# Weighing and summing the two expert rows of a token on TensorE instead of VectorE, with a buffer for every tile's rows

## The chip, the cores and the metric

The kernel runs on one core of a Trainium2 chip. The metric is device time in microseconds (us) of one execution; the time before is the median of three runs. TensorE (PE in the profile) multiplies matrices, VectorE (DVE), ScalarE (ACT) and GpSimd (POOL) work element by element, and SyncE (SP) issues DMAs. Each engine runs its own instruction stream in order and waits on semaphores.

## What is computed

One step of a one-layer encoder over 1024 prompt frames and 64 sample frames: norm, projection, two kinds of attention, output projection with a residual, then a mixture of experts, a second residual and a last norm. The change touches only what follows the experts. Cut to that:

```python
gate = jnp.sum(jax.nn.one_hot(e_idx, N_EXPERTS) * w_top[..., None], axis=1)   # two experts per token
hid = jax.nn.silu(a) * u * gate[..., None]
moe = jnp.einsum('sef,efd->sd', hid, w_down)
xp = xp + moe
y_prompt = rmsnorm(xp, g_final)
```

So each token's row of 1024 numbers gets the outputs of its two experts, each times its own weight, and the sum is normalised.

## The kernel before

The 1088 tokens lie in nine tiles of 128 rows (`NT` = 9, the last with 64 rows, `DEC`). The residual rows of all tiles stay in SBUF as `o_all`, a view of the region `big`. The experts run one after another (32 steps, `estep` on each engine); each step's output rows are scattered to the DRAM tensor `y_rows` (`y_dram`), which has one row for each token's first expert and, `TOK` rows further, one for its second. When GpSimd has seen the last scatter land, it raises `experts_done`, and the last stage begins.

The last stage, tile by tile, works like this. SP loads the gain `g_final` and then, for each tile, two transfers of 512 KB: the first expert's rows into `ya` (L472) and the second's into `yb` (L473). There are four pairs of these buffers, so SP issues four tiles at once, and the load of tile i+4 waits until VectorE has consumed tile i (`f_acc`). On VectorE `add_y` does two fused multiply-adds over 128x1024 elements (L1392 and L1395): `o_all` plus weight times `ya`, then plus weight times `yb`; the weights are the columns of `wgt`. On ScalarE `norm_f` squares and sums the row (L932) and takes the root (L935); its square writes into `fin[u]`, so it first waits until the store out of that buffer two tiles earlier has landed (`f_out_a`, `f_out_b`). VectorE's `scale_f` takes the reciprocal (L1400) and multiplies by it and the gain into `fin[u]` (L1402). SP then stores `fin[u]` to the output (L477; L488 for the sample rows).

There are two `fin` buffers, used in turn. VectorE's order is `add_y(0)`, then for each i `add_y(i+1)` and `scale_f(i)`. SP's order is: four tiles of loads, then for each i the load of tile i+4 and the store of tile i. TensorE has no work in this stage.

Nothing plans the order: every engine's stream is written out in the code. All these loads and stores are issued by SP. The lines that the prediction speaks of from the expert steps are L1753 (transposes of gathered rows), L1760 (gate and up products), L1766 (the down product: two matmuls, each 128x128 by 128x512 in f32), L1332, L1337 and L1349 (VectorE's copies and the first step of the gate).

Of the kernel before, what the change touches and what calls it, by code (L numbers as in the profile page):

```python
# [11 lines left out]
ALU = mybir.AluOpType  # L12
# [3 lines left out]
P = 128  # L16
D = 1024
C = D // P
SEQ, DEC, PAST, WIN = 1024, 64, 256, 128
# [20 lines left out]
NSLOT = 8  # L40
# [5 lines left out]
def build(nc, t):  # L46

    ctx = ExitStack()
    with ctx:
# [3 lines left out]
        def sem(name):  # L53
            return ctx.enter_context(nc.semaphore(name))
# [14 lines left out]
        def cut(region, at, *shape):  # L69
            n = int(np.prod(shape))  # L70
            ap = region[:, at:at + n]
            if len(shape) == 2:
                ap = ap.rearrange("p (a b) -> p a b", b=shape[1])
            return ap
# [59 lines left out]
        for name in ("den", "pg", "inv", "e21"):  # L134
# [21 lines left out]

        ya = [cut(fox, 2 * WSLOT + u * D, D) for u in range(4)]
        yb = [cut(fox, 2 * WSLOT + (4 + u) * D, D) for u in range(4)]
        work, work_at = sb_at("work", [P, 6 * D])
        x = [cut(work, u * D, D) for u in (0, 1, 4, 5)]  # L160
        xn = [cut(work, (2 + u) * D, D) for u in range(2)]


# [105 lines left out]
            v_idx v_g v_w v_gT v_gTc v_gu v_e v_s v_hid v_hT v_hTc v_dn v_y v_out experts_done  # L269
            f_acc f_stat f_rms f_rstd f_fin f_out_a f_out_b""".split()  # L270
        s = {n: sem(n) for n in names}
# [5 lines left out]
        y_out = [sem(f"y_out{u}") for u in range(4)]  # L277
        y_in = [sem(f"y_in{u}") for u in range(4)]

# [43 lines left out]
        def _(sp):  # L323
# [146 lines left out]

            def load_y(i, u, rows):
                sp.dma_start(ya[u][0:rows, :], y_dram[ds(i * P, rows), :]).then_inc(y_in[u], 16)  # L472
                sp.dma_start(yb[u][0:rows, :], y_dram[ds(i * P + TOK, rows), :]).then_inc(y_in[u], 16)  # L473

            def store(i, u):
                sp.wait_ge(s["f_fin"], i + 1)
                sp.dma_start(t["y_prompt"].rearrange("a s d -> (a s) d")[ds(i * P, P), :], fin[u]).then_inc(s["f_out_b" if u else "f_out_a"], 16)  # L477

            for i in range(4):
                load_y(i, i, P)  # L480
            for i in range(NT):
                if i + 4 < NT:
                    sp.wait_ge(s["f_acc"], i * 2 + 2)
                    load_y(i + 4, i % 4, P if i + 4 < SAMPLE else DEC)
                if i < SAMPLE:
                    store(i, i % 2)
            sp.wait_ge(s["f_fin"], NT)
# [146 lines left out]
        def _(act):  # L634
# [293 lines left out]
            def norm_f(i, u, rows):  # L928
                act.wait_ge(s["f_acc"], i * 2 + 2)
                if not (isinstance(i, int) and i < 2):  # L930
                    act.wait_ge(s["f_out_b" if u else "f_out_a"], (i - u) * 8)
                act.activation(fin[u][0:rows, :], o_all[0:rows, ds(i, 1), :].rearrange("p a n -> p (a n)"), ACT.Square,  # L932
                               accum_out=st[0:rows, u:u + 1]).then_inc(s["f_stat"], 1)
                act.wait_ge(s["f_stat"], i + 1)
                act.activation(st[0:rows, 2 + u:3 + u], st[0:rows, u:u + 1], ACT.Sqrt, bias=eps[0:rows, 0:1], scale=1.0 / D).then_inc(s["f_rms"], 1)  # L935
# [9 lines left out]
        def _(dve):  # L945
# [409 lines left out]
            def estep(tt, k, last=2):  # L1355
                if last >= 2:
                    copy_gT(tt + 2, k % 2)
                if last >= 1:
                    gate(tt + 1, (k + 1) % 2)
                copy_y(tt, k)  # L1360
# [4 lines left out]
            with dve.Fori(1, NE // 4 - 1) as j:  # L1365
                for k in range(4):
                    estep(j * 4 + k, k)
            for tt in range(NE - 4, NE):
                estep(tt, tt % 4, min(2, NE - 1 - tt))

            n_over = dve.value_load(over[0:1, 0:1], min_val=0, max_val=NOVER)
# [16 lines left out]

            def add_y(i, j, u, rows):
                dve.wait_ge(y_in[u], j * 32 + 32)  # L1390
                o = o_all[0:rows, ds(i, 1), :].rearrange("p a n -> p (a n)")
                dve.scalar_tensor_tensor(out=o, in0=ya[u][0:rows, :], scalar=wgt[0:rows, ds(i, 1)], in1=o,  # L1392
                                         op0=ALU.mult, op1=ALU.add).then_inc(s["f_acc"], 1)
                dve.wait_ge(s["f_acc"], i * 2 + 1)
                dve.scalar_tensor_tensor(out=o, in0=yb[u][0:rows, :], scalar=wgt[0:rows, ds(i + NT, 1)], in1=o,  # L1395
                                         op0=ALU.mult, op1=ALU.add).then_inc(s["f_acc"], 1)

# [8 lines left out]
            dve.wait_ge(s["g_late_in"], 32)  # L1406
            add_y(0, 0, 0, P)
            for i in range(NT):
                if i + 1 < NT:
                    add_y(i + 1, (i + 1) // 4, (i + 1) % 4, P if i + 1 < SAMPLE else DEC)  # L1410
                scale_f(i, i % 2, P if i < SAMPLE else DEC)

        @block.tensor
        def _(pe):
# [419 lines left out]
            pe.wait_ge(s["experts_done"], 1)  # L1834


# [48 lines left out]
```

## Time and profile before

| | us |
|---|---|
| median of three runs | 1018.29 (1015.46 to 1019.3) |
| the profiled execution | 1020.61 |
| its span, first to last instruction | 1018.4 |
| TensorE busy | 889.0 (87% of the span) |
| VectorE busy | 496.8 (49%) |
| ScalarE busy | 320.3 (31%) |
| mean granted TensorE clock, as a share of full speed | 0.935 |

The span is what the trace covers; 2.2 us of the profiled execution lie around it. Times in rows are counted from the span's start. A row of the chain of waits gives a start, a length, and what the end of the program was then waiting for. TensorE's last matmul of the experts ends at 962.5 us, SP issues the first load of the last stage at 968.55 us, and the span ends at 1018.4 us: the last stage is its last 50 us.

### The profile page before, as it was taken

To read this page: it belongs to the slowest core of one execution; us is meant where nothing else is said; L and a number is where in the kernel's file an instruction comes from. 1 tells how busy PE (TensorE), PEld (TensorE's weight loads), DVE (VectorE), ACT (ScalarE), POOL (GpSimd) and SP (SyncE) were. 2 spreads that over 40 slices of the span, in tenths; PEclk is the share of its full clock that TensorE was granted. 3 is DMA by queue.
4 is the path that set the end of the run, shared out by engine and by line. 5 is a ranking of instruction groups with operands and counts; after the bars stand their busy time and mean duration, and the time that the engine had idled before them with its cause. 6 is when DMAs were issued, how large, how long until landed. Compare 5 with 4: busy or idle time off the path is not lost.

```text
span 1018.4 us, 16954 instructions
## 1 busy us (share of the span) xinstructions
PE 889.0 (87%) x5859; PEld 776.4 (76%) x5871; DVE 496.8 (49%) x1204; ACT 320.3 (31%) x800; POOL 122.3 (12%) x204
## 2 busy tenths in 40 slices
PE   4999999999999999997999799999429999999700
PEld 4999999999787878787989778888417777777500
DVE  4631111111565656565767644554406644555367
ACT  5621111110333434432656633331102222222222
POOL 0000000000000000010000000011152343443200
PEclk9999999999999999997989889999659999999955
DMA  9301111111500000004000131221568899983195
GB/s 264 121 2 42 41 41 41 41 42 48 205 2 0 0 0 0 0 0 165 1 1 0 60 129 63 83 83 53 212 250 316 320 326 328 333 329 116 53 359 187
DMA packets 51597, 118.61 MB, mean 116 GB/s; under 512 B 13840, under 2 KB 23824, under 8 KB 51552
## 3 DMA queue, kind: packets, MB, share of 16 engines
q1 hardware_dynamic: 41728, 100.10, 27.8%
q0 software_dynamic: 9824, 17.91, 5.2%
q8 instruction: 28, 0.46, 0.2%
q14 instruction: 17, 0.14, 0.0%
HBM read 103.00 MB, written 30.71 MB: 131 GB/s over the span
## 4 chain that ended last, share of the span: by engine, by line
PE 79%; DVE 10%; DMA 4%; issue 3%; ACT 2%; POOL 1%; DVEq 0%; SPq 0%; POOLq 0%; ACTq 0%; another core or an unknown queue 0%
PE ps L1434 32%; PE ps L1760 10%; PE ps L1529 7%; PE ps L1565 7%; PE ps L1766 5%; PE ps L1545 3%; PE ps L1753 3%; PE ps L1616 2%; PE ps L1709 2%; PE ps L1510 2%; PE ps L1649 2%; DMA out_y_prompt<-big 1%; PE ps L1678 1%; DVE nm L1117 1%; DVE big L1402 1%
## 5 line engine op out<-in xcount | busy, mean ns | idle before, releaser
L1434 PE MATMUL ps<-wg_hi,xl 128*128 128x256 f32 x576 | 163.4, 284 | 0.2 <-DVE wg_lo L969 0.2
L1434 PE MATMUL ps<-wg_hi,xh 128*128 128x256 f32 x576 | 163.0, 283 | 0.0
L1434 PE MATMUL ps<-wg_lo,xh 128*128 128x256 f32 x576 | 163.0, 283 | 0.0
L1434 PEld LDWEIGHTS ps<-wg_hi,xl 128*128 128x128 f32 x576 | 110.6, 192 | 0.4 <-issue 0.4
L1434 PEld LDWEIGHTS ps<-wg_lo,xh 128*128 128x128 f32 x576 | 110.6, 192 | 0.0
L1434 PEld LDWEIGHTS ps<-wg_hi,xh 128*128 128x128 f32 x576 | 110.6, 192 | 0.0
L738 ACT ACTIVATE big<-ps,nm 128x384 f32<-128x384 f32 (+7 forms) x72 | 52.0, 722 | 123.2 <-DVE nm L1068 121.8
L1529 PE MATMUL ps<-big 128*128 128x512 f32 (+3 forms) x224 | 83.8, 487 | 1.0 <-DVE big L1060 0.8
L1565 PE MATMUL ps<-fox,big 128*128 x592 | 75.4, 271 | 1.2 <-DVE big L1080 1.2
L1760 PEld LDWEIGHTS ps<-fox,work 128*128 128x128 f32 x320 | 60.6, 190 | 19.6 <-issue 12.4
L1760 PE MATMUL ps<-fox,work 128*128 128x256 f32 x320 | 72.5, 379 | 2.1 <-DVE work L1332 2.1
L1565 PEld LDWEIGHTS ps<-fox,big 128*128 128x128 f32 x592 | 71.8, 192 | 2.9 <-issue 2.8
L1332 DVE COPY work<-ps 128x512 f32<-128x512 f32 x32 | 22.1, 691 | 106.2 <-PE ps L1753 106.1
L1068 DVE TENSOR_REDUCE nm<-ps 128x1 f32<-128x384 f32 (+7 forms) x72 | 52.9, 735 | 38.7 <-PE ps L1532 38.4
L973 DVE COPY fox<-ps 128x256 f32 (+1 forms) x27 | 11.4, 423 | 101.8 <-PE ps L1434 101.8
L1434 PE MATMUL ps<-w_out_h,oTl 128*128 128x512 f32 x144 | 58.1, 403 | 1.5 <-DVE oTl L1197 1.5
L1434 PE MATMUL ps<-w_out_h,oTh 128*128 128x512 f32 x144 | 57.2, 397 | 0.0
L1434 PE MATMUL ps<-w_out_l,oTh 128*128 128x512 f32 x144 | 57.0, 396 | 0.0
L1529 PEld LDWEIGHTS ps<-big 128*128 128x128 f32 x224 | 38.0, 196 | 17.5 <-issue 16.8
L1545 PE MATMUL ps<-cf,big 128*128 128x128 f32 x312 | 46.5, 275 | 1.2 <-ACT big L738 1.1
L778 ACT ACTIVATE big<-ps,nm 128x256 f32<-128x256 f32 (+1 forms) x72 | 32.6, 459 | 41.6 <-DVE big L1142 25.7
L1616 PE MATMUL ps<-big 128*128 128x128 f32 x272 | 42.0, 301 | 4.1 <-DVE big L1107 3.4
(255 smaller groups left out, 1688.1 us busy)
## 6 DMA issues: line engine op xcount, KB each, us to landing
fox<-in_w_gate SPq DMA_DIRECT2D x20, 512.0 KB, 4.8
fox<-in_w_up SPq DMA_DIRECT2D x20, 512.0 KB, 8.2
fox<-in_w_down SPq DMA_DIRECT2D x20, 512.0 KB, 8.0
work<-in_w_in SPq DMA_DIRECT2D x8, 1024.0 KB, 5.5
fox<-y_rows SPq DMA_DIRECT2D x16, 512.0 KB, 7.0
h_rows<-big SPq DMA_DIRECT2D x9, 512.0 KB, 2.6
work<-in_x_prompt SPq DMA_DIRECT2D x8, 512.0 KB, 6.9
fox<-in_w_out SPq DMA_DIRECT2D x1, 4096.0 KB, 12.8
```

Source lines behind the costliest of these rows:

```text
L738: act.activation(prob[k % 2][:, 0:n], ps[k % 2][:, 0:n], ACT.Exp, bias=nm[:, k % 2:k % 2 + 1], accum_out=rs[:, k % 4:k % 4 + 1]).then_inc( ...
L778: act.activation(sprob[k % 2][:, v, lo:2 * P], bank[k % 3][:, v * 256 + lo:v * 256 + 256], ACT.Exp, bias=nm[:, 2 * (k % 3) + v:1 + 2 * (k ...
L1068: dve.tensor_reduce(nm[:, k % 2:k % 2 + 1], ps[k % 2][:, 0:n], AX.X, ALU.max, negate=True).then_inc(s["nmax_done"], 1)
L1332: dve.tensor_copy(hgT[u][:, 4:8, :], bank[1].rearrange("p (c k) -> p c k", c=4)).then_inc(s["gT_cv"], 1)
L1434: mm = pe.matmul(out, xs[a](c), ws[b](c), start=(c + k == 0), stop=(c == C - 1 and k == 2))
L1529: pe.matmul(ps[k % 2][:, at_:at_ + w], q, kT[u][:, k0:k0 + w], start=(at_ % 512 == 0), stop=False, skip_group_check=True)
L1545: mm = pe.transpose(bank[4 + b // 4][:, (b % 4) * P:(b % 4) * P + P], prob[k % 2][:, b * P:(b + 1) * P], ident)
L1565: mm = pe.matmul(bank[6][:, (k % 2) * DH:(k % 2) * DH + DH], probT[k % 2][:, b * P:(b + 1) * P], v, start=(b == 0), stop=(b == nb - 1))
L1616: pe.matmul(bank[k % 3][:, v * 256 + b * P:v * 256 + (b + 1) * P], sqT[u][:, i * P:(i + 1) * P], skT[v][:, m * P:(m + 1) * P], start=(v == ...
L1753: mm = pe.transpose(bank[c // 4][:, (c % 4) * P:(c % 4) * P + P], src[:, c, :], ident)
L1760: mm = pe.matmul(bank[2 + u][:, 0:2 * FE].rearrange("p (m f) -> p m f", m=2), hgT[u][:, c, :], wv[:, c, :, :], start=(c == 0), stop=(c == ...
L1766: mm = pe.matmul(bank[4 + n], ex["hidT"][u], w[:, 2 * D + 512 * n:2 * D + 512 * n + 512], start=True, stop=True)
```

## The change

Before the last stage, VectorE makes 18 diagonal matrices of 128x128 (`diag`): the identity, each row times one token's weight, one matrix for each tile and expert. They lie in the region `swa`, in the weight slot of an expert that is done by then. Six of them follow each of the expert steps 28, 29 and 30 (`spread`).

In the last stage TensorE multiplies, for each tile, `diag` of the first expert with `ya` and adds `diag` of the second with `yb` in the same PSUM tile: four f32 matmuls, each with 512 moving columns. VectorE's `add_y` becomes one addition of that PSUM tile and `o_all`. PSUM has four such tiles, so TensorE's tile i waits for the addition of tile i-4.

Every tile has its own `ya` and `yb`. SP issues the loads of three tiles, and each further one when the tile three before it has landed; all loads come ahead of all stores in SP's stream.

```diff
-        ya = [cut(fox, 2 * WSLOT + u * D, D) for u in range(4)]
-        yb = [cut(fox, 2 * WSLOT + (4 + u) * D, D) for u in range(4)]
+        diag = cut(swa, WSLOT, 2 * NT, P)
+        assert 2 * NT * P <= WSLOT
...
+        ya = [cut(fox, 2 * i * D, D) for i in range(NP_T)] + [cut(work, 0, D)]
+        yb = [cut(fox, (2 * i + 1) * D, D) for i in range(NP_T)] + [cut(work, D, D)]
...
-            for i in range(4):
-                load_y(i, i, P)
             for i in range(NT):
-                if i + 4 < NT:
-                    sp.wait_ge(s["f_acc"], i * 2 + 2)
-                    load_y(i + 4, i % 4, P if i + 4 < SAMPLE else DEC)
-                if i < SAMPLE:
-                    store(i, i % 2)
+                if i >= 3:
+                    sp.wait_ge(y_in[i % 3], 32 * (i // 3))
+                load_y(i, P if i < SAMPLE else DEC)
+            for i in range(SAMPLE):
+                store(i, i % 2)
...
+            def spread(i):
+
+                if i == 0:
+                    dve.wait_ge(s["dn_done"], NE - NSLOT + 2)
+                for n in (i, i + NT):
+                    last = dve.tensor_scalar(diag[:, n, :], ident, wgt[:, n:n + 1], None, ALU.mult)
+                last.then_inc(s["f_diag"], 1)
+
             for tt in range(NE - 4, NE):
                 estep(tt, tt % 4, min(2, NE - 1 - tt))
+                if tt < NE - 1:
+                    for i in range(3):
+                        spread((tt - NE + 4) * 3 + i)
...
-            def add_y(i, j, u, rows):
-                dve.wait_ge(y_in[u], j * 32 + 32)
-                o = o_all[0:rows, ds(i, 1), :].rearrange("p a n -> p (a n)")
-                dve.scalar_tensor_tensor(out=o, in0=ya[u][0:rows, :], scalar=wgt[0:rows, ds(i, 1)], in1=o,
-                                         op0=ALU.mult, op1=ALU.add).then_inc(s["f_acc"], 1)
-                dve.wait_ge(s["f_acc"], i * 2 + 1)
-                dve.scalar_tensor_tensor(out=o, in0=yb[u][0:rows, :], scalar=wgt[0:rows, ds(i + NT, 1)], in1=o,
-                                         op0=ALU.mult, op1=ALU.add).then_inc(s["f_acc"], 1)
+            def add_y(i, rows):
+                dve.wait_ge(s["f_mm"], i + 1)
+                o = o_all[0:rows, i, :]
+                dve.tensor_tensor(o, ps[i % 4][0:rows, :], o, ALU.add).then_inc(s["f_acc"], 1)
...
+            for i in range(NT):
+                rows = P if i < SAMPLE else DEC
+                pe.wait_ge(s["f_diag"], i + 1)
+                pe.wait_ge(y_in[i % 3], 32 * (i // 3) + 32)
+                if i >= 4:
+                    pe.wait_ge(s["f_acc"], i - 3)
+                for c, y in enumerate((ya[i], yb[i])):
+                    for n in range(2):
+                        mm = pe.matmul(ps[i % 4][0:rows, 512 * n:512 * n + 512], diag[0:rows, i + c * NT, 0:rows],
+                                       y[0:rows, 512 * n:512 * n + 512], start=(c == 0), stop=(c == 1))
+                mm.then_inc(s["f_mm"], 1)
```

SP's stream in the last stage, before: the end of its alternation of loads (L472, L473) and stores (L477, L488).

```order
L472 DMA fox<-y_rows 128x1024 [waits f_acc]
L473 DMA fox<-y_rows 128x1024
L477 DMA out_y_prompt<-big 128x1024 [waits f_fin]
L472 DMA fox<-y_rows 64x1024 [waits f_acc]
L473 DMA fox<-y_rows 64x1024
L477 DMA out_y_prompt<-big 128x1024 [waits f_fin] x4
L488 DMA out_y_sample<-big 64x1024 [waits f_fin]
```

The same place in the changed kernel, from the load of tile 7 on (L474 and L475 are the loads, L479 and L488 the stores).

```order
L474 DMA fox<-y_rows 128x1024 [waits y_in1]
L475 DMA fox<-y_rows 128x1024
L474 DMA work<-y_rows 64x1024 [waits y_in2]
L475 DMA work<-y_rows 64x1024
L479 DMA out_y_prompt<-big 128x1024 [waits f_fin] x8
L488 DMA out_y_sample<-big 64x1024 [waits f_fin]
```

All eight stores of prompt rows now stand behind the last load; a load waits for an earlier load (`y_in`) and no longer for VectorE (`f_acc`).

VectorE's stream behind expert step 28 (`estep`), as a piece of the difference; L1373 is the new product of the identity and a weight column.

```order
 L1343 TENSOR_TENSOR big<-big,ps 128x128
 L1349 COPY work<-ps 128x512
+L1373 TENSOR_SCALAR swa<-cf,wgt 128x128 x6
 L1332 COPY work<-ps 128x512
 L1337 TENSOR_SCALAR big<-big 128x128
```

Six products stand between the copy that ends one step and the copy that begins the next; the same six stand behind steps 29 and 30.

VectorE's stream in the last stage, before: one tile's two fused multiply-adds, the reciprocal and scaling of the tile before, and the next tile.

```order
L1392 SCALAR_TENSOR_TENSOR big<-fox,wgt,big 128x1024 [waits y_in1]
L1395 SCALAR_TENSOR_TENSOR big<-fox,wgt,big 128x1024 [waits f_acc]
L1400 RECIPROCAL st<-st 128x1 [waits f_rms]
L1402 SCALAR_TENSOR_TENSOR big<-big,st,g 128x1024 [waits f_rstd]
L1392 SCALAR_TENSOR_TENSOR big<-fox,wgt,big 128x1024 [waits y_in2]
```

The same place in the changed kernel, from the branch around the overflow tiles on.

```order
L1383 UNCONDITIONAL_BRANCH
L1403 TENSOR_TENSOR big<-ps,big 128x1024 [waits f_mm,g_late_in]
L1403 TENSOR_TENSOR big<-ps,big 128x1024 [waits f_mm]
L1407 RECIPROCAL st<-st 128x1 [waits f_rms]
L1409 SCALAR_TENSOR_TENSOR big<-big,st,g 128x1024 [waits f_rstd]
```

One addition that waits for TensorE (`f_mm`) stands where two multiply-adds stood; the order of tiles is the same.

## Rows read from the trace of the kernel before

**Rows 1.** Windows of 10 us in the last stage; columns in the first line.
```profile
core 0: us, PE busy (x) PEld busy (x) DVE busy (x) ACT busy (x) POOL busy (x), PEclk, DMA share, GB/s
980.00:990.00 10.00, 0.00 (x0) 0.00 (x0) 9.46 (x11) 3.77 (x8) 0.00 (x0) 0.50 1.02 408
990.00:1000.00 10.00, 0.00 (x0) 0.00 (x0) 9.11 (x10) 2.89 (x6) 0.00 (x0) 0.50 1.00 345
1000.00:1010.00 10.00, 0.00 (x0) 0.00 (x0) 7.55 (x9) 4.33 (x9) 0.00 (x0) 0.50 0.30 115
```

**Rows 2.** Chain of waits, 940 to 1020 us: start, length, what.
```profile
951.97 1.72 PE ps L1766 x4
...
969.40 6.04 DMA fox<-y_rows
...
994.69 7.56 DMA out_y_prompt<-big
...
1009.35 2.63 DMA out_y_prompt<-big
```

**Rows 3.** Waits in the last stage: us in total, times, longest.
```profile
ACT big L932 <- DMA out_y_prompt<-big: 17.7, 6, 4.8
```

**Rows 4.** Timeline of the last stage, ACT and SP: start, length, engine, line, operation.
```profile
978.25 1.06 ACT L932 ACTIVATE big<-big 128x1024 f32<-128x1024 f32 x1 [15.11 <-DVE big L1395]
...
982.55 0.34 SPq L477 DMA_DIRECT2D out_y_prompt<-big  x1
...
987.02 1.06 ACT L932 ACTIVATE big<-big 128x1024 f32 x1 [4.65 <-DMA out_y_prompt<-big]
...
1012.06 1.06 ACT L932 ACTIVATE big<-big 64x1024 f32<-64x1024 f32 x1 [2.36 <-DMA out_y_prompt<-big]
...
1013.76 1.27 DVE L1402 SCALAR_TENSOR_TENSOR big<-big,st,g 64x1024 f32<-64x1024 f32 x1
1015.07 0.50 SPq L488 DMA_DIRECT2D out_y_sample<-big  x1
```

**Rows 5.** VectorE's groups by line and shape: count, busy us, mean ns.
```profile
L1392 DVE SCALAR_TENSOR_TENSOR big<-fox,wgt,big 128x1024 f32<-128x1024 f32 x8 | 10.2, 1280 | 12.3 <-DMA fox<-y_rows 12.3
L1068 DVE TENSOR_REDUCE nm<-ps 128x1 f32<-128x1024 f32 x8 | 9.8, 1224 | 9.6 <-PE ps L1532 9.6
L1337 DVE TENSOR_SCALAR big<-big 128x128 f32<-128x128 f32 x32 | 9.6, 300 | 6.1 <-ACT big L875 6.1
L1400 DVE RECIPROCAL st<-st 128x1 f32<-128x1 f32 x8 | 1.3, 159 | 3.4 <-ACT st L935 3.4
```

**Rows 6.** The load issued at 968.94 us (tile 0, first half): us to landing.
```profile
fox<-y_rows SPq DMA_DIRECT2D x1, 512.0 KB, 5.2
```

**Rows 7.** The load issued at 972.67 us (tile 3, second half): us to landing.
```profile
fox<-y_rows SPq DMA_DIRECT2D x1, 512.0 KB, 10.5
```

**Rows 8.** The load issued at 991.23 us (tile 7, second half): us to landing.
```profile
fox<-y_rows SPq DMA_DIRECT2D x1, 512.0 KB, 10.2
```

**Rows 9.** Timeline of VectorE, 945 to 963 us: idle before each in brackets.
```profile
952.01 0.69 DVE L1332 COPY work<-ps 128x512 f32<-128x512 f32 x1 [3.11 <-PE ps L1753]
...
957.49 0.23 DVE L1337 TENSOR_SCALAR big<-big 128x128 f32<-128x128 f32 x1 [2.42 <-ACT big L875]
...
962.54 0.69 DVE L1349 COPY cb<-ps 128x512 f32<-128x512 f32 x1 [2.15 <-PE ps L1766]
```

**Rows 10.** Timeline of TensorE: eight transposes at either clock.
```profile
757.26 1.97 PE L1753 MATMUL ps<-cf,work 128*128 128x128 f32 x8 [20.67 <-DMA work<-h_rows,big]
...
769.54 1.05 PE L1753 MATMUL ps<-cf,fox 128*128 128x128 f32 x8
```

**Rows 11.** Windows of 1 us, columns as in Rows 1: granted clock third from the end.
```profile
587.00:588.00 1.00, 0.88 (x2) 0.81 (x3) 0.17 (x1) 0.77 (x3) 0.00 (x0) 0.50 1.04 418
592.00:593.00 1.00, 1.00 (x5) 0.83 (x4) 0.00 (x0) 0.00 (x0) 0.00 (x0) 0.72 0.34 118
...
732.00:733.00 1.00, 1.00 (x6) 1.00 (x7) 0.05 (x1) 0.00 (x0) 0.51 (x1) 0.50 1.02 414
...
965.00:966.00 1.00, 0.00 (x0) 0.00 (x0) 0.00 (x0) 0.00 (x0) 0.15 (x1) 0.50 0.20 66
```

More of the change, by code:

```diff
@@ L269, in build @@
             v_idx v_g v_w v_gT v_gTc v_gu v_e v_s v_hid v_hT v_hTc v_dn v_y v_out experts_done
-            f_acc f_stat f_rms f_rstd f_fin f_out_a f_out_b""".split()
+            f_diag f_mm f_acc f_stat f_rms f_rstd f_fin f_out_a f_out_b""".split()
         s = {n: sem(n) for n in names}
@@ L277, in build @@
         y_out = [sem(f"y_out{u}") for u in range(4)]
-        y_in = [sem(f"y_in{u}") for u in range(4)]
+        y_in = [sem(f"y_in{u}") for u in range(3)]
         x_rows = t["x_prompt"].rearrange("a s d -> (a s) d")
@@ L469, in _, with load_y @@
             sp.dma_start(g1[:, :], row(t["g_final"], D)).then_inc(s["g_late_in"], 16)
-            def load_y(i, u, rows):
-                sp.dma_start(ya[u][0:rows, :], y_dram[ds(i * P, rows), :]).then_inc(y_in[u], 16)
-                sp.dma_start(yb[u][0:rows, :], y_dram[ds(i * P + TOK, rows), :]).then_inc(y_in[u], 16)
+            def load_y(i, rows):
+                sp.dma_start(ya[i][0:rows, :], y_dram[i * P:i * P + rows, :]).then_inc(y_in[i % 3], 16)
+                sp.dma_start(yb[i][0:rows, :], y_dram[i * P + TOK:i * P + TOK + rows, :]).then_inc(y_in[i % 3], 16)
             def store(i, u):
@@ L928, in norm_f @@
             def norm_f(i, u, rows):
-                act.wait_ge(s["f_acc"], i * 2 + 2)
+                act.wait_ge(s["f_acc"], i + 1)
                 if not (isinstance(i, int) and i < 2):
@@ L1406, in _ @@
             dve.wait_ge(s["g_late_in"], 32)
-            add_y(0, 0, 0, P)
+            add_y(0, P)
             for i in range(NT):
                 if i + 1 < NT:
-                    add_y(i + 1, (i + 1) // 4, (i + 1) % 4, P if i + 1 < SAMPLE else DEC)
+                    add_y(i + 1, P if i + 1 < SAMPLE else DEC)
                 scale_f(i, i % 2, P if i < SAMPLE else DEC)
```

## The prediction

> **What bounds the kernel now.** I read the page's shares first and then only the last stage, the 50 us after the experts, since the change touches little else. Three views matter, in this order.
>
> The 10-us windows show TensorE idle at clock 0.50, VectorE busy 9.46 of 10 us from 980 to 990, and the DMA engines fully shared out at 408 GB/s; only after 1000 us does the DMA share fall to 0.30 [rows 1]. So two resources are full side by side in the first half: VectorE and the transfers. The chain of waits then shows what the end hung on: the first loads (6.04 us), VectorE, and, twice, a store that had to land: 7.56 us from 994.69 and 2.63 us from 1009.35 [rows 2]. The waits say who hung on it: ScalarE waited 17.7 us in six pieces for output stores, because the square of tile i writes into the buffer out of which tile i-2 is stored [rows 3]. So VectorE is the busiest engine, but a loop through two buffers (square, root, scaling, store, landing) stands right beside it, and it ends last.
>
> **The transfers do not get faster.** The kernel moves the same bytes. From the first load (issued 968.94, 5.2 us, landed 974.1) to the eighth (issued 972.67, 10.5 us, landed 983.2) lie seven transfers in 9.0 us: 1.29 us for each 512 KB, in the order of issue [rows 6, 7]. A load that no longer waits for VectorE joins the same full pipe, so own buffers buy nothing by themselves: cost and gain nil. In the new order the queue does not run dry either: when a tile has landed, two tiles (5.2 us) are still under way, and a transfer by itself lands 2.63 us after its issue [rows 2].
>
> **What moves is the first store.** Number the 512-KB transfers: tile 0 ends with the second, at 969.40 + 6.04 = 975.4 [rows 2]. Tile 5 ends with the twelfth: 975.4 + 10 x 1.29 = 988.3. Only then does SP issue tile 8's loads, and behind them, at about 989.2, the first store. Tile 8's two halves count as one transfer, the fifteenth after 975.4: they land at 994.8, and the first store behind them at 996.1. Before, it was issued at 982.55 and ScalarE went on at 987.02 [rows 4]. So the square of tile 2, which needs that buffer, starts near 996.2, some 9 us later than before.
>
> **TensorE.** A down product is two f32 matmuls with 512 columns, in 1.72 us at full clock [rows 2]; a tile has four, so 3.44 us, and nine tiles 31.0 us (the last has 64 rows but the same columns). TensorE's clock is at 0.50, its lower level of 1.2 GHz, 3 us after its last matmul [rows 11], and eight transposes take 1.97 us there and 1.05 us at 2.4 GHz [rows 10]. So a tile costs 6.88 us cold. After another pause the clock came back during dense matmuls with 512 columns: they start at 587.1 (0.88 of that window is busy), and a mean of 0.72 in the window at 592 puts the rise at 592.6, 5.4 us later [rows 11]. I take that: half of 5.4 us is lost, tile 0's product ends at 981.6 and tile 8's at 975.5 + 31.0 + 2.7 = 1009.2. Data come every 2.6 us, so TensorE never waits for them.
>
> The Trainium skill, "TensorE: Matmul & The Clock Gate", section "HAM oscillation — how this bites in real kernels", speaks against the change here: where each tile's matmuls are shorter than the wait for the next tile's data, every tile starts cold. By that rule the sum would be the cold rival's below. The rows speak against it, since 3.44 us of matmuls stand against 2.6 us of data.
>
> **VectorE.** Two multiply-adds of 1.28 us become one addition. An addition of a 128x1024 PSUM tile is not in the trace; its neighbours are a reduction of the same PSUM shape (1.22 us) and the old multiply-add from SBUF (1.28 us) [rows 5]. I take 1.25. A tile then costs 1.25 + 0.16 + 1.28 and two gaps of 0.04, or 2.8 us in place of 4.1: 1.3 us less, 12 us over nine tiles. That is the gain that could be hoped for, and I expect none of it to reach the end, because TensorE now needs 3.44 us a tile and the buffer loop nearly as much.
>
> The 18 diagonals cost 0.30 us each by the same operation and shape [rows 5], six at a time 1.8 us. They lie in gaps of 3.11, 2.42 and 2.15 us in which VectorE waits for TensorE or ScalarE [rows 9], so I count nothing. Queued behind them are the next step's copies. That operation once took 0.45 us beside GpSimd's work; at that price the last two gaps would be short by 0.3 and 0.6 us, which is the most it can cost; a gain is excluded, as nothing is removed there.
>
> **The sum.** From 996.2 the buffer loop sets the pace. One round: from the start of the square to the issue of the store 3.01 us (1012.06 to 1015.07 for the last tile) [rows 4], then 2.63 us to the landing on a quiet pipe [rows 2] and some 0.05 us to the next square, 5.7 us for two tiles. VectorE in turn needs 5.6 us for two tiles, so it sometimes comes late; I take 5.8, and 6.2 as the upper end. Tile 2 to tile 8 are three rounds: 17.4 us, so the square of tile 8 starts at 1013.6. TensorE's tile 8 is done 4 us before that, so a clock that comes back some 4 us later would still cost nothing. Before, that square started at 1012.06 [rows 4], and what follows it (scaling, the last store, the end) is the same work: 6.3 us. The span ends at 1019.9 in place of 1018.4: +1.5 us. The profiled execution would be 1022.1 instead of 1020.6. That execution lies 2.3 us above the median of the runs shown, so on the median: 1018.3 + 1.5 = 1019.8.
>
> **The rivals.**
>
> *TensorE sets the end, slightly faster.* If stores pass the queued loads, the loop starts early, and the last product at 1009.2 leads. Behind it come the addition of tile 7 and tile 8 and scalings: store 6 is issued 0.7 us before the last product ends and lands 2.0 us after it, then 3.0 us from square to last store and 3.3 us to the end: 8.4 us, so 1017.6, or -0.8 on the median: 1017.5. With the clock at full from the first matmul it would be 1014.9, -3.5. For it: the old trace's transfers are not strictly in order late in the stage. Against: the eight first loads were.
>
> *The full VectorE gain.* 12 us less would give 1006. TensorE's 31.0 us after 975.5 forbid it, at any clock. It would take matmuls much shorter than those of the down products.
>
> *The store lags.* Of the old trace's last loads one took 10.2 us [rows 8] and one store 7.56 us [rows 2], though the pipe moved only 345 GB/s by then [rows 1]. If the first store, which I have at 6.9 us (989.2 to 996.1), took 10.2 us, the loop would start 3.3 us later: 1023.1 on the median; a second such lag would carry it past 1023.4, where slower begins.
>
> *The clock stays down: slower.* In the window at 732 TensorE is busy all through with the router's small products and still at 0.50 [rows 11]. If the diagonals did not raise it, nine tiles would take 9 x 6.88 = 61.9 us and end at 1037.4; with a tail of 7.7 us the span ends at 1045.1, on the median 1045. It decides from the point where the clock comes back more than 10 us after the first product.
>
> *The change does not do what it says.* Buffers of their own free the loads from VectorE, but the pace of the pipe is unchanged; this is in the forecast.
>
> **How the numbers follow.** Forecast (loop behind the late first store, 1018 to 1022): 0.58. TensorE's tail (1015 to 1018): 0.17. Store lag (1022 to 1026): 0.14, half of it above the bound of 0.5%, about what a measurement of this kernel can tell from no change (5.1 us, 1013.2 to 1023.4). Cold clock (1045): 0.07. Faster than 1013, by a mechanism that I don't see: 0.04. Predicted 1019.8; range 1015 to 1026, which leaves out the cold clock, the last case and the ends of the others. Slower: 0.07 + 0.07 + 0.03 for a forecast loop at 6.2 us a round with late diagonals, 0.17. Faster 0.04, same 0.79.
>
> **What would show it.** The first output store issued near 989, and landing near 996; ScalarE's wait for output stores longer than 17.7 us; the square of tile 8 near 1013.6; TensorE's clock at 0.50 until about 981 and then 1.00, products 3.44 us apart and the last one done near 1009; VectorE idle in pieces after 990. The forecast is wrong if the first store lands well before tile 8's loads do, if TensorE's products end after 1013, or if the expert steps 29 to 31 are longer than before.

## The result and the profile after

The changed kernel takes 1023.23 us (median of 17 runs) where the kernel before takes 1018.29 (17 runs): a ratio of 1.005, 95% interval 1.0034 to 1.0067, or 3.5 to 6.8 us more. The forecast was 1019.8 with a range of 1015 to 1026: the sign and the range held, but of the 5 us only 1.5 had been worked out. The profiled execution took 1022.04 us with a span of 1019.8.

I measure the last stage from the issue of the gain's load to the end of the span, because the work ahead of it ends at times up to 8 us apart from one profile to the next (964.6 to 972.5 us). The stage took 49.85 us before (968.55 to 1018.4) and 52.92 us after (966.88 to 1019.8).

The first view is again that of the 10-us windows; the columns are those of [rows 1].

```profile
980.00:990.00 10.00, 10.00 (x24) 4.37 (x23) 6.37 (x7) 4.17 (x7) 0.00 (x0) 1.00 1.03 410
990.00:1000.00 10.00, 10.00 (x25) 4.48 (x24) 3.32 (x4) 2.83 (x6) 0.00 (x0) 1.00 0.61 189
1000.00:1010.00 10.00, 7.48 (x18) 2.39 (x16) 8.75 (x12) 4.33 (x9) 0.00 (x0) 0.95 0.52 210
```

TensorE is busy until 1007.5. VectorE, busy 9.1 to 9.5 of 10 us before, is down to 6.37 and 3.32, and catches up only after 1000. The chain of waits (start, length, what) says what it waited behind; it answers to [rows 2].

```profile
966.88 0.34 SPq L471
...
979.53 7.30 DMA fox<-y_rows
...
986.85 0.49 SPq L474
987.39 0.59 SPq L475
988.02 8.22 DMA out_y_prompt<-big
...
999.38 2.60 DMA out_y_prompt<-big
...
1005.12 2.60 DMA out_y_prompt<-big
...
1010.86 2.61 DMA out_y_prompt<-big
```

It runs through the loads, the issue of tile 8's two loads, the first store, and then three rounds of the loop through two output buffers, with stores issued 5.74 us apart at the end (999.38, 1005.12, 1010.86). TensorE's products do not stand in it. ScalarE's waits (us in total, times, longest; [rows 3]) and its timeline ([rows 4]) show the other side of the same thing: the square of tile 2 waited 10.28 us for the first store.

```profile
ACT big L932 <- DMA out_y_prompt<-big: 18.7, 6, 10.3
```

```profile
996.36 1.06 ACT L932 ACTIVATE big<-big 128x1024 f32 x1 [10.28 <-DMA out_y_prompt<-big]
...
1013.55 1.06 ACT L932 ACTIVATE big<-big 64x1024 f32<-64x1024 f32 x1 [1.56 <-DMA out_y_prompt<-big]
```

TensorE's timeline: eight tiles from 974.17, the ninth done at 1007.5, 6 us before the last square.

```profile
974.17 29.74 PE L1851 MATMUL ps<-fox,swa 128*128 128x512 f32 x64 [13.34 <-DMA fox<-y_rows]
1003.84 3.64 PE L1851 MATMUL ps<-work,swa 64*64 64x512 f32 x8
```

In the windows of 1 us the granted clock (third from the end) rises in the window at 978, 4 us after the first product. The pipe's rate (last column) halves at 991 although its share stays near 1, while tile 8's loads are landing.

```profile
974.00:975.00 1.00, 0.83 (x1) 0.50 (x2) 0.00 (x0) 0.00 (x0) 0.00 (x0) 0.50 1.01 414
978.00:979.00 1.00, 1.00 (x3) 0.39 (x3) 0.00 (x0) 0.00 (x0) 0.00 (x0) 0.86 1.04 414
979.00:980.00 1.00, 1.00 (x4) 0.43 (x3) 0.01 (x1) 0.00 (x0) 0.00 (x0) 1.00 1.01 406
991.00:992.00 1.00, 1.00 (x4) 0.44 (x3) 0.44 (x1) 0.00 (x0) 0.00 (x0) 1.00 0.93 176
992.00:993.00 1.00, 1.00 (x3) 0.38 (x2) 0.00 (x0) 0.00 (x0) 0.00 (x0) 1.00 1.03 217
```

VectorE's groups by line and shape ([rows 5]): the addition takes 1.22 us, a diagonal 0.28.

```profile
L1409 DVE SCALAR_TENSOR_TENSOR big<-big,st,g 128x1024 f32<-128x1024 f32 x8 | 10.3, 1285 | 0.3
L1403 DVE TENSOR_TENSOR big<-ps,big 128x1024 f32<-128x1024 f32 x8 | 9.8, 1221 | 22.2 <-PE ps L1851 22.2
L1373 DVE TENSOR_SCALAR swa<-cf,wgt 128x128 f32<-128x128 f32 x18 | 3.8, 279 | 0.0
```

Two questions were open. Is it the loop behind the late first store, or TensorE? And why do the timed runs say 5 us where the stages differ by 3.1?

### The profile page after: what moved, and what is told of

It is laid out like the page before. It is cut to its first block, busy times and chain, and to the rows that moved or that the text cites. A ratio compares the mean times of both kernels' runs of the same rounds, so it can differ in the third digit from the quotient of the medians.

```text
span 1019.8 us, 17109 instructions
## 1 busy us (share of the span) xinstructions
PE 921.2 (90%) x5931; PEld 787.5 (77%) x5943; DVE 488.5 (48%) x1213; ACT 320.2 (31%) x800; POOL 122.6 (12%) x204
## 4 chain that ended last, share of the span: by engine, by line
PE 79%; DVE 8%; DMA 6%; issue 3%; ACT 2%; POOL 1%; SPq 1%; DVEq 0%; POOLq 0%; ACTq 0%; another core or an unknown queue 0%
PE ps L1441 32%; PE ps L1767 10%; PE ps L1536 7%; PE ps L1572 7%; PE ps L1773 5%; PE ps L1552 3%; PE ps L1760 3%; PE ps L1623 2%; PE ps L1716 2%; PE ps L1517 2%; DMA fox<-y_rows 2%; DMA out_y_prompt<-big 2%; PE ps L1656 1%; PE ps L1685 1%; DVE nm L1117 1%
## 5 line engine op out<-in xcount | busy, mean ns | idle before, releaser
L1536 PE MATMUL ps<-big 128*128 128x512 f32 (+3 forms) x224 | 85.9, 497 | 1.1 <-DVE big L1060 0.8
L1068 DVE TENSOR_REDUCE nm<-ps 128x1 f32<-128x384 f32 (+7 forms) x72 | 52.9, 735 | 41.0 <-PE ps L1539 40.6
L662 ACT ACTIVATE fox<-ps 128x256 f32 (+1 forms) x27 | 10.4, 386 | 109.2 <-PE ps L1441 109.2
```

What stands on the lines that cost most here:

```text
L1068: dve.tensor_reduce(nm[:, k % 2:k % 2 + 1], ps[k % 2][:, 0:n], AX.X, ALU.max, negate=True).then_inc(s["nmax_done"], 1)
L1536: pe.matmul(ps[k % 2][:, at_:at_ + w], q, kT[u][:, k0:k0 + w], start=(at_ % 512 == 0), stop=False, skip_group_check=True)
```

## The experiments

The theory at the start: the first store, issued behind all loads, holds the loop through two buffers. The rival: TensorE's 31 us of products set the end. All results in one table; the stage is that of each kernel's profiled execution, the ratio that of the timed runs to the kernel before on the same chip.

| kernel | stage, us | ratio (95%) |
|---|---|---|
| before: three profiles | 49.85, 47.0, 46.5 | |
| before, its copy timed | | 0.9995 (0.9975 to 1.0016) |
| after: two profiles | 52.9, 52.9 | 1.005 (1.0034 to 1.0067), 1.0042 (1.0021 to 1.0063) |
| after, stores between loads | 48.5 | 1.0022 (1.0007 to 1.0037) |
| after, nine output buffers | 47.3 | 1.0003 (0.9988 to 1.0019) |
| after, half the products | 52.7 | 1.0057 (1.0035 to 1.0079) |
| before with the new buffers and order | 57.0 | 1.009 (1.0064 to 1.0116) |
| before, nine output buffers | 46.2 | 0.9997 (0.9975 to 1.0018) |
| after without tile 8's loads | 49.6 | single run |
| nine buffers, 13 extra products | 47.5 | 0.9989 (0.9968 to 1.001) |
| same, 16 extra, two tiles on VectorE | 43.6 | 0.9956 (0.9934 to 0.9977) |
| same, 19 extra | 42.2 | 0.9936 (0.9911 to 0.996) |

### What sets the end: four kernels

**Stores between the loads.** Three stores are issued between the last loads:

```diff
                 load_y(i, P if i < SAMPLE else DEC)
-            for i in range(SAMPLE):
+                if i >= 6:
+                    store(i - 6, i % 2)
+            for i in range(3, SAMPLE):
                 store(i, i % 2)
```

> The changed kernel with one thing undone: SP issues the stores of tiles 0, 1 and 2 between the last loads (behind the loads of tiles 6, 7 and 8) instead of behind all of them. Loop theory (the late first store shifts the loop through the two output buffers): store 0 is issued near 986 us and lands near 991 instead of 996.3, the square of tile 8 starts near 1008 to 1009 instead of 1013.5, and the last stage, from the issue of the gain's load to the end, takes 48.5 to 50 us instead of 52.9: 3 to 4 us faster than the changed kernel, about the time of the kernel before. TensorE theory (nine tiles of f32 products with a cold start set the end): no change, 52.5 to 53 us.

The stage fell from 52.9 to 48.5 us. The first store was issued 18.3 us after the gain's load (21.1 in the changed kernel, 14.0 in the kernel before [rows 4]) and landed after 5.21 us instead of 8.22. In the chain of waits:

```profile
979.34 8.59 PE ps L1853 x16
987.96 1.23 DVE big L1405
...
990.60 5.21 DMA out_y_prompt<-big
```

Here the store waited for TensorE's first two tiles (8.59 us, where two tiles at the full clock take 6.86) and not for loads. So the products by themselves bring the first store later than in the kernel before. The timed runs put this kernel 2.2 us behind the kernel before, not at "about the time" of it, as expected.

**Nine output buffers**, so that no square waits for a store:

```diff
-        fin = [cut(big, free0 + 7 * D + u * D, D) for u in range(2)]
+        fin = [cut(big, free0 + u * D, D) for u in range(NT)]
...
-                if not (isinstance(i, int) and i < 2):
-                    act.wait_ge(s["f_out_b" if u else "f_out_a"], (i - u) * 8)
+                if i >= 2:
+                    act.wait_ge(s["f_fin"], i - 1)
```

> The changed kernel with an output buffer for every tile in place of two, so that no square waits for a store; the order of loads and stores stays. Loop theory: ScalarE's waits for output stores vanish, the end follows TensorE's last product (near 1007.5) by some 8 us, and the last stage takes 48 to 49.5 us instead of 52.9: about 1018 to 1019 us. TensorE theory: the buffers are not what the end waits for, 52.5 to 53 us. If the late stores themselves (a pipe still full of them) set the end, 51 to 52 us.

The stage was 47.3 us, and now TensorE does set the end: its products run without a pause (timeline of TensorE), and VectorE and ScalarE follow 3.43 us apart.

```profile
975.50 29.13 PE L1847 MATMUL ps<-fox,swa 128*128 128x512 f32 x64 [13.06 <-DMA fox<-y_rows]
1004.56 3.65 PE L1847 MATMUL ps<-work,swa 64*64 64x512 f32 x8
```

**Half the products**: the second expert's rows are loaded but left out of the sum.

```diff
-                for c, y in enumerate((ya[i], yb[i])):
+                for c, y in enumerate((ya[i],)):
```

> The changed kernel without the second expert's product: TensorE does two matmuls a tile instead of four, everything else is as in the changed kernel (the sum leaves out the second expert's rows, which are still loaded). Loop theory: no change, the square of tile 8 starts within 1 us of where it did, the last stage takes 52 to 53 us. TensorE theory: nine tiles cost 15 us less of TensorE, and the end comes at least 4 us earlier, 49 us or less.

The stage stayed at 52.7 us with half of TensorE's work gone. The TensorE theory falls for the changed kernel.

**The new buffers and order with the old arithmetic** (the kernel before, with the buffers for every tile, and SP's order of loads and stores, of the changed one):

```diff
-                if i + 4 < NT:
-                    sp.wait_ge(s["f_acc"], i * 2 + 2)
-                    load_y(i + 4, i % 4, P if i + 4 < SAMPLE else DEC)
-                if i < SAMPLE:
-                    store(i, i % 2)
+                if i >= 3:
+                    sp.wait_ge(y_in[i % 3], 32 * (i // 3))
+                load_y(i, P if i < SAMPLE else DEC)
+            for i in range(SAMPLE):
+                store(i, i % 2)
```

> The kernel before with the buffers and the order of loads and stores of the changed kernel alone; the two multiply-adds stay on VectorE. Loop theory: the first store is as late as in the changed kernel (issued near 988 to 989, landed near 996), VectorE stands still until then with 23 us of work left, and the last stage takes 54 to 57 us against 49.8: 1023 to 1026 us, so that the change's arithmetic alone gains 1 to 4 us and its order alone loses 4 to 7. If the order is harmless: 1018, as before, and the loss of the change belongs to its arithmetic.

57.0 us, the slowest of all. ScalarE's waits (as in [rows 3]):

```profile
ACT big L930 <- DMA out_y_prompt<-big: 28.1, 6, 15.5
```

So the loss is there without the new arithmetic: it comes from the new buffers and order, which this run doesn't separate (in the changed kernel, the order of stores alone is worth 4.4 us, 52.9 to 48.5). In that order the new arithmetic wins 4.1 us back (57.0 to 52.9): here VectorE sets the pace behind the late store with 3.91 us a tile, while the loop of the changed kernel takes 5.74 us for two. With own output buffers, where the loop is gone, the new arithmetic wins nothing: 46.2 us with the old one (below), 47.3 with the new; these two kernels differ in their load buffers and order as well.

### What the kernel before usually takes: four runs

Against the kernel before, the timed runs of these four kernels and of the changed one came out 2 to 3.6 us worse than their stages do against its 49.85 us. A new theory: that one profile of before held a lag (the load of 10.2 us [rows 8] and the store of 7.56 us [rows 2]).

**Before, unchanged, twice more.**

> The kernel before, unchanged, as a second look at its last stage. So far the last stage (from the issue of the gain's load to the end of the span) took 49.8 us in the one profile of the kernel before, and 52.9 us in the changed kernel, 3.1 us more, where the timed runs differ by 5. Lag theory: the one profile of before held a lag by chance, a load of 10.2 us and a store of 7.56 us on a pipe that was not full, and a usual last stage is shorter: 46.5 to 48 us here, with no store above 5 us, ScalarE's waits for stores below 15 us in total, and a run time at the median. Rival: the lag belongs to the order of loads and stores of that kernel; then the stage is again 49 to 50.5 us with a store of 7 us or more, and the difference lies ahead of the last stage. Ratio 1.000 by both.

> The kernel before, unchanged, a third look: its last stage was 49.8 us in the first profile and 47.0 us in the second. If the first held a chance lag, 46.8 to 47.5 us here, with no store above 5.5 us; if such lags are as usual as not, 49 to 50 us with a store of 7 us or more.

Stages of 47.0 and 46.5 us. In the chain of waits of the second profile the store that took 7.56 us in [rows 2] took 5.18:

```profile
993.31 5.18 DMA out_y_prompt<-big
...
1005.59 2.65 DMA out_y_prompt<-big
```

In the third profile only the last store stands in the chain:

```profile
1005.54 2.64 DMA out_y_prompt<-big
```

ScalarE waited 18.1 and 17.5 us in total for stores, not less than 15 as expected, and the store of 5.18 us is just above the 5 expected: the sum is about the same in all three (17.7 in [rows 3]), and most of it costs nothing, as the run with nine output buffers below shows. What holds is the stage. Why the first execution lagged stays open, and so does how often it happens: in the run with nine output buffers the same store, that of tile 3 (issued at 990.29), took 7.7 us, without harm, since no square waits for it there. So it lagged in two of the four profiles with this order of loads and stores.

**After, unchanged.**

> The changed kernel, unchanged, as a second look. Theory now: its last stage is 52.9 us whenever it is run, since its first store always stands behind all loads and lands 8.1 to 8.3 us after its issue (three kernels with that order showed 8.22, 8.12 and 8.25), while the usual last stage of the kernel before is 47.0 us and the profiled one of 49.8 us held a lag. Then here: stage 52.5 to 53.3 us, store 8.1 to 8.3 us, ratio 1.004 to 1.007. Rival (chance lag in the one profile of the changed kernel): store near 6.9 us, stage near 51.5 us.

52.85 us, the first store 8.31 us: the changed kernel's stage is steady. By stages the change then costs 52.9 - 46.8 = 6.1 us, against 4.3 and 5.1 us (ratios 1.0042 and 1.005) in the timed runs with intervals of 2.1 and 1.7 us either way. Against the mean of all three profiles of the kernel before, 47.8 us, it is 5.1 us; three are too few to say which is the usual stage.

**Before, with nine output buffers** (the edit that gave the changed kernel nine, here in the kernel before).

> The kernel before with nine output buffers, so that no square waits for a store; order of loads and stores and the old multiply-adds stay. VectorE is then the only bound: it goes on from the first addition (7 us after the gain's load is issued) with 3.91 us a tile and a tail of 4.6 us from the last scaling, a stage of 46 us. If the loop through two buffers was what the end hung on in the kernel before, as its chain of waits says, the stage falls from 49.8 to 46 us and the ratio is 0.996 to 0.998; if that chain showed a chance lag, VectorE was the bound all along: the stage is 46 us too, but the ratio is 0.998 to 1.000 and the kernel before by itself shows 47. With the own buffers taken as the change's new arithmetic against the old one at equal buffers, TensorE's way (stage 47.3) is then no faster than VectorE's (46).

46.2 us and no change that can be measured. Against the two later profiles of the kernel before, the loop through two buffers is worth 0.3 to 0.8 us, and VectorE was the bound; against the first, with its lag, 3.7 us.

### Why the first store takes 8.2 us: one run

**Without tile 8's loads.** The sample tile's products take tile 7's rows, so the sample rows of the output are another sum.

```diff
-            for i in range(NT):
+            for i in range(NT - 1):
                 if i >= 3:
                     sp.wait_ge(y_in[i % 3], 32 * (i // 3))
                 load_y(i, P if i < SAMPLE else DEC)
...
-                pe.wait_ge(y_in[i % 3], 32 * (i // 3) + 32)
+                v = min(i, NT - 2)
+                pe.wait_ge(y_in[v % 3], 32 * (v // 3) + 32)
...
-                for c, y in enumerate((ya[i], yb[i])):
+                for c, y in enumerate((ya[v], yb[v])):
```

> The changed kernel without the two loads of the sample tile (64 rows, 256 KB each); its products take the rows of the tile before, so that the sample rows of the output are another sum. In the changed kernel the first store landed 29.4 us after the gain's load was issued. Size theory: a load of 64 rows holds the pipe as long as one of 128 rows (the pipe moved only 176 to 217 GB/s at a full share there), 2.6 us for the two; without them the first store lands 26.4 us after the gain's issue, and the stage is 49.9 us. Rival (they cost half, 1.3 us, as forecast, and the rest of the lag is the store's own): 28.1 us and a stage of 51.6 us.

The first store's row in the chain of waits, and a window of 1 us at the same place as above:

```profile
987.29 7.11 DMA out_y_prompt<-big
```

```profile
991.00:992.00 1.00, 1.00 (x4) 0.45 (x3) 0.49 (x1) 0.00 (x0) 0.00 (x0) 1.00 1.02 410
```

The store landed at 994.40, 26.0 us after the gain's load (968.37), and not 29.4; the pipe kept to some 410 GB/s up to 994, and the stage was 49.6 us. So the two loads of 64 rows, half a transfer each by size, had delayed the first store by 3.3 us, more than the 2.6 us of two loads of 128 rows. By an estimate from the rate of the two slow windows (176 and 217 GB/s) their 512 KB take 2.7 us; where the other 0.6 us went is not shown. The kernel before loads the same 64 rows into `fox` instead of `work`, and it has such a window too while they are under way:

```profile
999.00:1000.00 1.00, 0.00 (x0) 0.00 (x0) 1.00 (x2) 0.00 (x0) 0.00 (x0) 0.50 0.90 168
```

The Trainium skill, "SBUF — State Buffer", section "Door 1: The DMA port swizzle (why `[64,N]` ≈ `[32,N]`)", gives a reason: partitions 0 to 63 reach only half of the memory's ports, for which it gives 196 GB/s measured and some 218 at most. The rates in the traces lie near these figures; no run here shows the ports themselves.

### A version that is faster: three runs

**Nine buffers and 13 extra products** ahead of the stage, whose result nobody reads, to keep the clock up:

```diff
+            pe.wait_ge(s["f_diag"], NT)
+            for _ in range(13):
+                pe.matmul(ps[0][:, 0:512], ident, diag[:, 0:4, :].rearrange("p a n -> p (a n)"), start=True, stop=True)
             pe.wait_ge(s["experts_done"], 1)
```

> The changed kernel with nine output buffers, and with thirteen extra products of 128x128 by 128x512 on TensorE between the end of the experts and the first rows, whose result nobody reads. With own buffers alone TensorE set the pace (products 3.43 us apart, the first one at the lower clock, stage 47.3 us). If the cold start costs half of the 4 us that the clock took to rise, the stage is 45.3 us and the clock is 1.00 from the first product on; if the clock falls in the pause before the first rows all the same, 47.3. Ratio by stage alone: 0.998 of the kernel with own buffers.

No gain, 47.5 us: the extra products (L1839) ended 1.92 us before the rows came. Timeline of TensorE, then windows of 1 us:

```profile
962.25 11.32 PE L1839 MATMUL ps<-swa,cf 128*128 128x512 f32 x26
975.50 8.80 PE L1850 MATMUL ps<-fox,swa 128*128 128x512 f32 x16 [1.92 <-DMA fox<-y_rows]
```

```profile
975.00:976.00 1.00, 0.51 (x1) 0.30 (x2) 0.00 (x0) 0.00 (x0) 0.00 (x0) 1.00 1.04 426
976.00:977.00 1.00, 1.00 (x3) 0.49 (x2) 0.00 (x0) 0.00 (x0) 0.00 (x0) 0.56 1.01 414
...
979.00:980.00 1.00, 1.00 (x3) 0.47 (x2) 0.00 (x0) 0.00 (x0) 0.00 (x0) 0.74 1.01 410
```

The clock held through the pause (1.00 in the window at 975), fell to 0.50 some 0.6 us after TensorE was busy again, and came back 3.4 us after that.

**Two tiles on VectorE**: tiles 0 and 4 by the old multiply-adds, seven on TensorE, 16 extra products.

```diff
+        DT = (0, 4)
+        PT = [i for i in range(NT) if i not in DT]
...
+                if i in DT:
+                    dve.wait_ge(y_in[i % 3], 32 * (i // 3) + 32)
+                    dve.scalar_tensor_tensor(out=o, in0=ya[i][0:rows, :], scalar=wgt[0:rows, i:i + 1], in1=o,
+                                             op0=ALU.mult, op1=ALU.add).then_inc(s["f_diag"], 1)
...
+                if i in DT:
+                    continue
```

> The same with sixteen extra products, and tiles 0 and 4 summed on VectorE with the old two multiply-adds, TensorE keeping seven tiles. TensorE theory (with own buffers its 3.43 us a tile is the bound): tile 1's rows are there 9.6 us after the gain's load is issued, seven tiles take 24.1 us, and 7.6 us follow: a stage of 41 to 42 us. Transfer theory: the pipe becomes the bound, 25.5 transfers of 512 KB at 1.29 us behind a first one that lands 5.6 us after the gain's issue, 38 us, and at the end lags like those of the kernel before: 44 to 47 us, with squares that wait for VectorE and VectorE for loads rather than for products. Ratio to the kernel before 0.994 to 0.996 by the first, 0.998 to 1.000 by the second.

43.6 us: faster than both kernels, though above the 41 to 42 expected. The pause was 2.1 us and the clock fell here too, as the products began (at 974.51), for 3.4 us:

```profile
974.00:975.00 1.00, 0.49 (x1) 0.50 (x2) 0.53 (x1) 0.37 (x1) 0.00 (x0) 0.75 1.02 418
```

In the chain of waits TensorE leads up to the product of tile 3. From there on VectorE runs without a gap and is the bound, so the transfer theory falls; the chain holds nothing else until the last square:

```profile
974.51 12.24 PE ps L1864 x24
...
986.78 1.23 DVE big L1410
...
989.39 1.21 DVE big L1402
...
1000.88 1.14 DVE big L1410
...
1002.04 1.16 ACT big L934 x2
```

**The same with 19 extra products.**

> Nine output buffers, tiles 0 and 4 on VectorE, and nineteen extra products ahead of the stage instead of sixteen, so that they run until the rows of tile 1 have landed. With sixteen they ended 2.1 us before those rows, and the granted clock was 0.50 again from 975 to 977.5 us, right behind the pause; the stage was 43.6 us. Pause theory: without the pause the clock stays at 1.00, which saves the 2.0 us of the cold start, less at most 0.5 us if the extra products run late: stage 41.5 to 42.2 us, ratio to the kernel before 0.993 to 0.995. Rival: the clock falls at the start of the real products all the same: 43.6 us.

42.2 us, and a ratio of 0.9936: some 6.5 us faster than before. Now the extra products (L1850) run up to the first real one, and the clock stays at 1.00:

```profile
963.02 16.47 PE L1850 MATMUL ps<-swa,cf 128*128 128x512 f32 x38
979.33 1.88 PE L1864 MATMUL ps<-fox,swa 128*128 128x512 f32 x4
```

```profile
979.00:980.00 1.00, 1.00 (x4) 0.48 (x3) 0.00 (x0) 1.00 (x2) 0.00 (x0) 1.00 1.00 410
```

The stage is 1.4 us shorter than with 16 extra products; the intervals of those two timed ratios overlap, so this step is shown by the traces alone.

## Why the prediction was partly right

Times here are counted from the issue of the gain's load, at 968.55 us in the trace on which the forecast rests.

- **Transfers and the first store: right in kind.** It was forecast to be issued at 20.65 us and to land at 27.55; it was issued at 21.14 and landed at 29.36. The step that failed is "Tile 8's two halves count as one transfer": counted at 1.29 us, they delayed the store by 3.3. The rival of a lagging store had the right place, and the time fell into its band of 1022 to 1026, but by luck: the store took 8.22 us where that rival wanted 10.2, and the rest of the time came from the baseline (below). Its cause is the 64 rows, and so it took about as long in every run of that order (8.22, 8.31, 8.12 and 8.25 us). That rival spoke of "only 345 GB/s"; the share of 1.00 beside it [rows 1] said that the pipe was full all the same.
- **The loop: right.** 5.74 us a round against 5.8. The square of tile 8 was forecast at 45.05 and came at 46.67; the 1.6 us are the store's. The stage was forecast at 51.35 and took 52.92.
- **The baseline: wrong.** "That execution lies 2.3 us above the median of the runs shown", and so the same 2.3 us came off both sides. But the excess lay in the last stage of that one execution itself: its last square came at 43.5 us, in the two other profiles at 40.7 and 40.2. The rows for it stood there, the load of 10.2 us and the store of 7.56 us; I used them for a rival of the changed kernel and not against the number that I compared it with. This error is 2.8 to 3.3 us against either of the other two profiles and 2.1 against the mean of all three, the larger one in each case. With it 1.5 + 1.6 + 3.0 = 6.1 us by stages, or 5.1 with the mean, against the 5 of the timed runs.
- **What bounded the kernel before: half right.** VectorE, yes; the loop that "ends last" cost 3.7 us in that execution and 0.3 to 0.8 in the two others. With nine output buffers the kernel before gains nothing that can be measured in the timed runs.
- **TensorE: right, and not the bound.** A tile took 3.43 us, the clock came back after 4.0 us instead of 5.4, and the last product was done at 40.6 us as forecast (40.65); that it fits so closely is luck, as the first product began 0.3 us later and the low clock cost some 0.3 us less. Its rival falls with the halved products. The slower rival of the cold clock did not come: the clock stood at 1.00 from 979 to 1009 us, and no tile after the first started cold. So the case that the prediction took from the Trainium skill, "TensorE: Matmul & The Clock Gate", section "HAM oscillation — how this bites in real kernels", did not arise: the products ran without a pause.
- **VectorE: right.** The addition took 1.22 us against 1.25, and nothing of the gain reached the end. The diagonals cost nothing: from a copy some 20 us ahead of the first of them to the last copy of the experts lie 35.19 us in both kernels (927.35 to 962.54 [rows 9] and 925.68 to 960.87). Timeline of VectorE, before:

```profile
927.35 0.69 DVE L1332 COPY work<-ps 128x512 f32<-128x512 f32 x1 [2.77 <-PE ps L1753]
```

and after (L1760 there is L1753 of the kernel before), where the gaps of 3.11, 2.42 and 2.15 us of [rows 9] are still 1.94, 1.25 and 0.98 us long:

```profile
925.68 0.69 DVE L1332 COPY work<-ps 128x512 f32<-128x512 f32 x1 [2.77 <-PE ps L1760]
...
947.15 1.25 DVE L1373 TENSOR_SCALAR swa<-cf,wgt 128x128 f32<-128x128 f32 x6
...
950.34 0.69 DVE L1332 COPY work<-ps 128x512 f32<-128x512 f32 x1 [1.94 <-PE ps L1760]
...
955.82 0.23 DVE L1337 TENSOR_SCALAR big<-big 128x128 f32<-128x128 f32 x1 [1.25 <-ACT big L875]
...
960.87 0.69 DVE L1349 COPY cb<-ps 128x512 f32<-128x512 f32 x1 [0.98 <-PE ps L1773]
```

## What to carry to other kernels

Work taken off the busiest engine pays only when the next limit is moved too: here the same products lost 5 us behind stores that queued after all loads, and came out 6.5 us ahead with a buffer for every output tile, two of nine tiles left on VectorE, and the clock kept up. Where an output store frees a buffer, issue it ahead of loads that nobody waits for yet. Before a stage of one profile becomes the baseline of a sum, read it in a second one: here one of three was 3 us longer than the others, mostly by one store that lagged.

## What the hardware showed that was not expected

Loads of 64 rows cost at least as much of the pipe as loads of 128 rows: two of them delayed a store by 3.3 us, with 176 and 217 GB/s at shares of 0.93 and 1.03, against 410. And TensorE's granted clock fell when a pause was already over: 1.92 us without work, then 0.50 from 0.6 us after work had resumed, for 3.4 us. Behind a pause of 2.1 us it fell as the work resumed, and with no pause it stayed at 1.00. That the pause is the cause rests on these three kernels.
